# Gates and branches of two groups placed between the steps of the sample scan, and norms beside the up-projections

**Profiler page.** How to read it: one execution, slowest core, us unless ns; L and a number is a source line. 1 busy time by engine, 2 the same in 40 slices (tenths; PEclk the granted TensorE clock), 3 DMA queues, 4 the chain that set the end, 5 groups by cost and what they waited for, 6 DMA issues and landing times.

```text
span 2243.5 us, 38291 instructions; the slowest of 8 cores (2216.8 to 2243.5 us)
## 1 busy us (share of the span) xinstructions
PE 1912.2 (85%) x14255; PEld 1056.0 (47%) x14255; DVE 787.9 (35%) x1413; ACT 765.7 (34%) x1564; POOL 402.5 (18%) x460
## 2 busy tenths in 40 slices
PE   4979978999868888788898873879987999989998
PEld 2434453444425556555567752344433444544443
DVE  2123223142244564564645542322333132232311
ACT  1122233131255455456555530243452221222211
POOL 1010000010112212212232234222332010100101
PEclk9989988999979899899998875889998999989999
DMA  8942042035200000000013075741377520220201
GB/s 155 193 111 71 10 116 85 10 102 125 82 24 23 6 7 30 6 7 15 7 25 24 12 128 153 169 134 43 132 177 162 122 94 1 76 76 1 94 1 57
DMA packets 66012, 160.55 MB, mean 72 GB/s; under 512 B 15395, under 2 KB 33315, under 8 KB 60806
## 3 DMA queue, kind: packets, MB, share of 16 engines
q1 hardware_dynamic: 48886, 107.12, 14.8%
q0 software_dynamic: 16944, 50.97, 13.6%
HBM read 168.37 MB, written 42.65 MB: 94 GB/s over the span
## 4 chain that ended last, share of the span: by engine, by line
PE 70%; DVE 8%; issue 7%; ACT 6%; DMA 5%; POOL 2%; another core or an unknown queue 1%; DVEq 0%; SPq 0%; ACTq 0%; POOLq 0%
PE ps L509 15%; PE ps L512 14%; PE ps L529 13%; PE ps L948 5%; PE ps L598 5%; PE ps L955 2%; PE ps L981 2%; DVE acc L1405 2%; PE ps L757 2%; ACT P L1197 1%; DVE nmax L1538 1%; PE ps L787 1%; PE ps L762 1%; DMA Xn<-x_p 1%; DMA Xr<-x_p 1%
## 5 line engine op out<-in xcount | busy, mean ns | idle before, releaser
L509 PE MATMUL ps<-hT,wup 128*128 128x512 bf16 (+1 forms) x1760 | 372.9, 357 | 32.6 <-DVE hT L1293 20.2
L512 PE MATMUL ps<-hT,wup 128*128 128x512 bf16 (+1 forms) x1760 | 366.3, 352 | 0.0
L529 PE MATMUL ps<-wdn,actT 128*128 128x512 bf16 x1496 | 330.7, 381 | 24.8 <-DMA wdn<-w_down 14.7
L1343 DVE TENSOR_TENSOR actT<-ps,sg 128x512 bf16<-128x512 f32 (+1 forms) x220 | 134.3, 612 | 538.0 <-PE ps L512 498.6
L1684 POOL TENSOR_TENSOR Xr<-Xr,tmp 128x1024 f32<-128x1024 f32 x51 | 119.5, 2344 | 1081.0 <-DVE tmp L1330 1039.4
L1048 ACT ACTIVATE sg<-ps 128x512 bf16<-128x512 f32 (+1 forms) x220 | 117.1, 533 | 501.8 <-PE ps L509 482.0
L509 PEld LDWEIGHTS ps<-hT,wup 128*128 128x128 bf16 x1760 | 163.0, 100 | 204.3 <-issue 44.9
L512 PEld LDWEIGHTS ps<-hT,wup 128*128 128x128 bf16 x1760 | 163.0, 100 | 171.6 <-issue 9.7
L529 PEld LDWEIGHTS ps<-wdn,actT 128*128 128x128 bf16 x1496 | 145.3, 98 | 201.6 <-issue 33.8
L598 PE MATMUL ps<-hB,wfm 128*128 128x512 bf16 (+1 forms) x840 | 188.5, 374 | 14.5 <-ACT acc L1095 5.8
L948 PE MATMUL ps<-hC,wgate 128*128 128x512 bf16 (+1 forms) x640 | 134.9, 355 | 18.6 <-DVE sga L1605 9.4
(11 more groups left out here) (256 smaller groups left out, 2464.0 us busy)
## 6 DMA issues: line engine op xcount, KB each, us to landing
wup<-w_up POOLq DMA_DIRECT2D x22, 1024.0 KB, 17.9
x_d<-Xr SPq DMA_DIRECT2D x34, 512.0 KB, 3.9
Xr<-x_d SPq DMA_DIRECT2D x34, 512.0 KB, 3.6
Xn<-x_d SPq DMA_DIRECT2D x17, 512.0 KB, 5.0
Xn<-x_p SPq DMA_DIRECT2D x16, 512.0 KB, 6.3
Xr<-x_p SPq DMA_DIRECT2D x16, 512.0 KB, 4.3
y_p<-Xr SPq DMA_DIRECT2D x16, 512.0 KB, 2.7
wdn<-w_down POOLq DMA_DIRECT2D x4, 1536.0 KB, 47.7
```

Source lines behind the costliest of these rows:

```text
L509: x = e.matmul(bank(k, b, T), lhsT=k.wup[:, j, 0, c, :], rhs=k.hT[:, c, 0:T], start=(c == 0), stop=(c == 7))
L512: x = e.matmul(bank(k, b + 1, T), lhsT=k.wup[:, j, 1, c, :], rhs=k.hT[:, c, 0:T], start=(c == 0), stop=(c == 7))
L529: x = e.matmul(bank(k, b + hh), lhsT=k.actT[:, j, i * 128:(i + 1) * 128], rhs=k.wdn[:, j, hh * 512:(hh + 1) * 512], start=(j == 0), stop=( ...
L1343: e.tensor_tensor(out=k.actT[:, j, 0:T], in0=bank(k, (i % 3) * 2 + 1, T), in1=k.sg[i % 2][:, 0:T], op=ALU.mult).then_inc(*S['actT'].by(w, ...
```

**Starting point.**

| what | value |
|---|---|
| median of 3 runs | 2236.1 us (2231.96 to 2238.93) |
| the profiled execution | 2245.0 us |
| its span, slowest core (core 1) | 2243.5 us; the cores 2216.8 to 2243.5 us |
| mean granted TensorE clock of the cores | 0.92 to 0.927 |
| PE busy | 1912.2 us (85%) |
| DVE, ACT, POOL busy | 787.9, 765.7, 402.5 us |
| first matmul of the sample scan, first of the merge | at 1355.7 us, at 1417.9 us |
| gates of the first 4-tile group | 1417.9 to 1461.4 us |

**Reference program.**

```python
x = x + 0.5 * rms_norm(swiglu_ffn(rms_norm(x, ffn1_norm_pre), ffn1_w_up, ffn1_w_down), ffn1_norm_post)
h = rms_norm(x, mix_norm_pre)
# z = h @ w_in, split into qa ka va | qkvb | zb | ab bb | ga gb
# oa: attention over the last 128 keys, with a sink per head
# ob: causal conv (4) + silu on qkvb, gated delta net over blocks, gated rms norm
def step(s, xs):                       # the delta net's scan
    v_new = v_u_n - k_cum_n @ s
    o = q_dec_n @ s + qk_n @ v_new
    s = s * g_tot_n + k_dec_n.T @ v_new
m = (sigmoid(ga) * (oa @ w_branch_a) + sigmoid(gb) * (ob @ w_branch_b)) @ w_out
x = x + rms_norm(m, mix_norm_post)
x = x + 0.5 * rms_norm(swiglu_ffn(rms_norm(x, ffn2_norm_pre), ffn2_w_up, ffn2_w_down), ffn2_norm_post)
```

**Change tried.** The merge's half units of the first two groups (tiles 0 to 3 and 4 to 7: 32 half units, hu 0 to 31) become entries of PLAN and are woven evenly between the 18 steps of the sample scan. They use banks 0 and 1 alone, and sigmoid buffers of their own; GpSimd adds their halves there too. A third mT buffer holds a further group, so the outputs through w_out of group 0 follow in the gates of group 2, those of group 1 in group 3's, those of groups 2 and 3 in group 4's. The sample tile's group moves from second to fourth. The scan's o step writes bank 6. The loads of h, oa and ob for the merge are issued during the scan, and the spread of the keys for a head is an entry of its own (after k of the head before).

In the FFNs, the first two tiles of the next group are normed by ScalarE and VectorE beside the up-projections (at up-projection 8 and 11) and transposed after the first half of the first down-projection. At the start, x tiles 2 and 3 are loaded into the buffers Xr, without waiting for Xn. At the merge's end two more banks take outputs, and the order of its last norms and transposes is another. The new rows of the sample's key and value caches leave in 2 transfers in place of 32, and those stores come later in SP's list. The transposes of the mixer's last first-phase tile stand at place 12 of PLAN and not 6.

```diff
-MERGE_GROUPS = [[0, 1, 2, 3], [16], [4, 5, 6, 7], [8, 9, 10, 11], [12, 13, 14, 15]]
+MERGE_GROUPS = [[0, 1, 2, 3], [4, 5, 6, 7], [8, 9, 10, 11], [16], [12, 13, 14, 15]]
+
+FILL = 2
+FILLED = 16 * FILL
 SAMPLE = 16
+
+NORM_AT = (8, 11)
...
+def normed_in(groups, gi, i):
+
+    rest = next_tiles(groups, gi)[2:]
+    return rest if len(groups[gi]) == 1 else rest[i:i + 1]
...
-    for s in ('x0', 'x1', 'v0', 'v1', 'o0', 'k0', 'o1', 'k1', 'x2', 'v2', 'x3', 'o2', 'k2', 'v3', 'o3', 'k3'):
-        plan.append(('S', s[0], int(s[1])))
-    plan += [('D', 'so', SAMPLE), ('D', 'sn', SAMPLE)]
+    steps = ('x0', 'x1', 'v0', 'v1', 'o0', 'k0', 'o1', 'k1', 'x2', 'v2', 'x3', 'o2', 'k2', 'v3', 'o3', 'k3')
+    chain = [('S', s[0], int(s[1])) for s in steps] + [('D', 'so', SAMPLE), ('D', 'sn', SAMPLE)]
+    plan += weave(chain, [('gate', gi, c8, half) for gi in range(FILL) for c8 in range(8) for half in range(2)])
...
+            nxt = next_tiles(FFN_GROUPS, gi)
             for hh in range(2):
                 for j in range(22):
                     if gi == 0 and i == 0 and hh == 0 and j in (0, 6, 12, 17):
@@ -529,7 +555,12 @@
                     x = e.matmul(bank(k, b + hh), lhsT=k.actT[:, j, i * 128:(i + 1) * 128], rhs=k.wdn[:, j, hh * 512:(hh + 1) * 512],
                                  start=(j == 0), stop=(j == 21))
                 x.then_inc(*S['out_mm'].by(w, n, hh))
-            pe_norm_transposes(q, k, w, next_tiles(FFN_GROUPS, gi, i))
+                if hh == 0 and i == 0:
+                    pe_norm_transposes(q, k, w, nxt[:2], nxt)
+                elif hh == 0:
+                    pe_norm_transposes(q, k, w, normed_in(FFN_GROUPS, gi, i - 1), nxt)
+            if nt == 1:
+                pe_norm_transposes(q, k, w, normed_in(FFN_GROUPS, gi, 0), nxt)
...
     elif step == 'o':
         q.wait_ge(*S['qd'].at(d))
-        if h == 0:
-            q.wait_ge(*S['spec'].at(NDENSE - 1))
-            q.wait_ge(*S['spec'].at(NDENSE - 2))
+
+        q.wait_ge(*S['vnew'].at(d, h + 1 if h == 0 else h))
         for b in range(16):
             cols = slice(8 * b, 8 * b + 8)
-            e.matmul(k.ps[:, 1, h * 128 + 8 * b:h * 128 + 8 * b + 8], lhsT=k.Ssb[j][:, b, :], rhs=k.qd[0][:, h, cols],
+            e.matmul(k.ps[:, 6, h * 128 + 8 * b:h * 128 + 8 * b + 8], lhsT=k.Ssb[j][:, b, :], rhs=k.qd[0][:, h, cols],
                      start=(b == 0), stop=False)
-        q.wait_ge(*S['vnew'].at(d, h))
-        x = e.matmul(k.ps[:, 1, hcol(h)], lhsT=k.vnew[:, h, :], rhs=k.QKd[0][:, h, :], start=False, stop=True)
+        x = e.matmul(k.ps[:, 6, hcol(h)], lhsT=k.vnew[:, h, :], rhs=k.QKd[0][:, h, :], start=False, stop=True)
...
+def gate_bank(hu):
+
+    return 0 if hu < FILLED else (hu - FILLED) % 3 * 2
+
+
+def pe_gate(q, k, gi, c8, half):
+
+    e, S = q.e, k.sig
+    nt, sl = len(MERGE_GROUPS[gi]), gi % 2
+    T = nt * 128
+    hu = (gi * 8 + c8) * 2 + half
+    b = gate_bank(hu)
+    if c8 == 0 and half == 0:
+        q.wait_ge(*S['hC_in%d' % sl].at(gi))
+    if gi == 0:
+        q.wait_ge(*S['wmrg_in%d' % (c8 // 2)].at(1))
+    if hu == 0:
+        q.wait_ge(*S['spec'].at(NDENSE - 1))
+        q.wait_ge(*S['spec'].at(NDENSE - 2))
+    elif hu < FILLED:
+        q.wait_ge(*S['sgate'].at(hu - 1))
+    elif hu < FILLED + 3:
+        q.wait_ge(*S['mm'].at(FILLED - 1))
+        q.wait_ge(*S['state'].at(3))
+        q.wait_ge(*S['oln'].at(SAMPLE))
+    else:
+        q.wait_ge(*S['mm'].at(hu - 3))
+    for c in range(8):
+        x = e.matmul(bank(k, b, T), lhsT=k.wgate[:, 2 * c8 + half, c, :], rhs=k.hC[sl][:, 0:nt, c, :],
+                     start=(c == 0), stop=(c == 7))
+    x.then_inc(*S['gate_mm'].by('g', hu))
+    if c8 == 0:
+        q.wait_ge(*S['oC_in%d' % sl].at(gi, 1))
+    if 0 < hu < FILLED:
+        q.wait_ge(*S['mm'].at(hu - 1))
+    src = k.oaC[sl] if half == 0 else k.obC[sl]
+    for c in range(4):
+        x = e.matmul(bank(k, b + 1, T), lhsT=k.wbr[:, 2 * c8 + half, c, :], rhs=src[:, 0:nt, c, :],
+                     start=(c == 0), stop=(c == 3))
+    x.then_inc(*S['gate_mm'].by('b', hu))
+
+
+def outputs_at(gi, c8):
+
+    if gi == 2 and c8 % 2 == 1:
+        return [(0, c8 // 2)]
+    if gi == 3 and c8 % 2 == 1:
+        return [(1, c8 // 2)]
+    if gi == 4 and c8 % 2 == 1:
+        return [(2, c8 // 2)] + ([(3, 0)] if c8 == 7 else [])
+    return []
...
-    hu = 0
-    for gi, tiles in enumerate(MERGE_GROUPS):
-        nt, sl = len(tiles), gi % 2
-        T = nt * 128
-        q.wait_ge(*S['hC_in%d' % sl].at(gi))
+    for gi in range(FILL, 5):
         for c8 in range(8):
-            if gi == 0:
-                q.wait_ge(*S['wmrg_in%d' % (c8 // 2)].at(1))
             for half in range(2):
-                b = (hu % 3) * 2
-                if hu >= 3:
-                    q.wait_ge(*S['mm'].at(hu - 3))
-                for c in range(8):
-                    x = e.matmul(bank(k, b, T), lhsT=k.wgate[:, 2 * c8 + half, c, :], rhs=k.hC[sl][:, 0:nt, c, :],
-                                 start=(c == 0), stop=(c == 7))
-                x.then_inc(*S['gate_mm'].by('g', hu))
-                if c8 == 0:
-                    q.wait_ge(*S['oC_in%d' % sl].at(gi, 1))
-                src = k.oaC[sl] if half == 0 else k.obC[sl]
-                for c in range(4):
-                    x = e.matmul(bank(k, b + 1, T), lhsT=k.wbr[:, 2 * c8 + half, c, :], rhs=src[:, 0:nt, c, :],
-                                 start=(c == 0), stop=(c == 3))
-                x.then_inc(*S['gate_mm'].by('b', hu))
-                hu += 1
-            if gi > 0 and c8 % 2 == 1 and c8 // 2 < len(MERGE_GROUPS[gi - 1]):
-                pe_output(q, k, gi - 1, c8 // 2, 6)
+                pe_gate(q, k, gi, c8, half)
+            for g, i in outputs_at(gi, c8):
+                pe_output(q, k, g, i, 6)
     q.wait_ge(*S['mm'].at(78))
-    pe_norm_transposes(q, k, 2, [0, 1])
-    pe_output(q, k, 4, 0, 6)
-    pe_norm_transposes(q, k, 2, [2, 3])
-    for i in range(1, 4):
-        pe_output(q, k, 4, i, 6 if i % 2 == 0 else 4)
+    pe_norm_transposes(q, k, 2, [0, 1], [0, 1, 2, 3])
+    for i in range(4):
+        pe_output(q, k, 4, i, LAST_OUT[i])
+        if i == 1:
+            pe_norm_transposes(q, k, 2, [2, 3], [0, 1, 2, 3])
+
+
+def merged(k, gi):
+    return k.mT[gi % 3]
+
+
+
+LAST_OUT = (6, 2, 4, 6)
...
+            if i in (NORM_AT[0], NORM_AT[1]) and NORM_AT.index(i) < len(next_tiles(FFN_GROUPS, gi)):
+                act_norm(q, k, w, next_tiles(FFN_GROUPS, gi)[NORM_AT.index(i)])
...
+def pool_gate(q, k, gi, c8):
+    e, S = q.e, k.sig
+    T = len(MERGE_GROUPS[gi]) * 128
+    hu = (gi * 8 + c8) * 2
+    if gi == 0 and c8 == 0:
+        q.wait_ge(*S['oaS'].at(1))
+    if gi == 1 and c8 == 0:
+        q.wait_ge(*S['small_out'].at('sample'))
+    a, b = gate_buffers(k, hu)
+    q.wait_ge(*S['mm'].at(hu + 1))
+    if gi >= 3 and c8 == 0:
+        q.wait_ge(*S['out_mm'].at(1, first(MERGE_GROUPS, gi - 3) + 3, 1))
+    e.tensor_tensor(out=merged(k, gi)[:, c8, 0:T], in0=a[:, 0:T], in1=b[:, 0:T], op=ALU.add).then_inc(*S['mT'].by(gi, c8))
...
+def norm_source(k, w, n):
+
+    return k.Xr if w == 0 and n in (2, 3) else k.Xn
+
+
+def norm_loaded(k, w, n):
+    S = k.sig
+    return S['Xr_in%d' % (n % 2)].at('norm', n) if w == 0 and n in (2, 3) else S['Xn_in%d' % (n % 2)].at(w, n)
...
+        e.dma_start(out=k.nk_s[:, 120:128, :], in_=k.kvout[:, 0:128]).then_inc(*out.by('nk'))
+        e.dma_start(out=k.nv_s[:, 120:128, :], in_=k.kvout[:, 128:256]).then_inc(*out.by('nv'))
         for b in range(16):
-            e.dma_start(out=k.nk_s[b, 120:128, :], in_=k.kvout[8 * b:8 * b + 8, 0:128]).then_inc(*out.by('nk', b))
-            e.dma_start(out=k.nv_s[b, 120:128, :], in_=k.kvout[8 * b:8 * b + 8, 128:256]).then_inc(*out.by('nv', b))
...
-        elif p[0] == 'S' and p[1] == 'x' and p[2] == 0:
-            sp_merge_load(q, k, 0)
+        elif p[0] == 'S' and p[1] == 'x' and p[2] < 2:
+
+            if p[2] == 0:
+                q.wait_ge(*S['ob'].at(SAMPLE - 1))
+            else:
+                q.wait_ge(*S['yw'].at(SAMPLE, levels(SAMPLE)))
+            sp_merge_load(q, k, p[2])
+        elif p[:4] == ('gate', 1, 1, 0):
+            sp_merge_load(q, k, 2)
+        elif p[0] == 'S' and p[1] == 'v' and p[2] == 2:
+            sp_specials(q, k, 4, 0)
```

More of the change, by code:

```diff
@@ L238, in declare @@
     k.KQV, k.qT, k.zsT = [], [], []
+    slot0 = r.at
     for i in range(2):
@@ L363, in weave, with next_tiles @@
     return [v for _, _, v in sorted(out, key=lambda y: y[:2])]
-def next_tiles(groups, gi, i):
+def next_tiles(groups, gi):
     if gi + 1 >= len(groups):
         return []
-    n, m = len(groups[gi]), len(groups[gi + 1])
-    base = sum(len(g) for g in groups[:gi + 1])
-    return [base + j for j in range(m) if j * n // m == i]
+    base = first(groups, gi + 1)
+    return list(range(base, base + len(groups[gi + 1])))
+def normed_in(groups, gi, i):
+    rest = next_tiles(groups, gi)[2:]
+    return rest if len(groups[gi]) == 1 else rest[i:i + 1]
 def first(groups, gi):
```

(128 more changed lines are left out.)

121 lines of the change are left out of this document (57 added, 64 removed).

**Forecast.** The prediction took TensorE as the bound (busy 1912.2 of 2243.5 us), with about 331 us idle to win from; 33 + 12 + 15 + 3 = 63 us, less about 8, gave 55 us: 2181 us, range 2150 to 2215.

**After the run.** Run time stayed within half a per cent, down by 0.3%.

| kernel | median, us | ratio to the kernel before, 95% interval |
|---|---|---|
| before | 2239.4 (12 runs) | |
| changed | 2233.9 (12 runs, from 2225.4) | 0.997 [0.9957, 0.9983] |
| changed, timed again (11 runs) | 2245.2 beside 2239.8 of before | 1.0004 [0.9978, 1.003] |

55 us were forecast and about 5 came.

A forecast was written before the change was run, and what follows sets the result against it.

The forecast's parts named there:

- the last term of the sum: Across the kernel: about 8 us taken off for new waits on post-norms, transfers pulled into a busy DMA stretch, and banks.
- Sample scan with the 32 half units: Scan plus two groups, about 155 us: 110 us of PE work and some 14 us of waits left, gain 33 us.
- the rival of the prediction in which gates in the scan cost double: Scan: clock stays near 0.53, gate units cost twice 2.59 us, scan part loses some 50 us; ends near 2256 us; slower 0.05.
- The one-tile group: Merge gates: its units waited 2.92 us four times for the product; running beside other outputs gains 12 us.
- FFN norms beside the up-projections: FFNs: of 24.2 us waits for normed tiles outside the first 60 us, norms beside up-projections recover about 15.
- Start: Kernel start: the earlier start loads gain perhaps 3 us of PE's waits for normed tiles.

**Why the prediction was wrong.**

The main cause of the measured outcome: the change did save time, about 70 us on the mean of the cores, most of it by the filled scan and the earlier norms, and about 63 us of that came back behind them. Work that had been hiding transfers was moved away from them, and norms whose x tile comes late were put into the middle of an in-order list. In the parts of the merge that now follow the scan, PE idled 24 us more for the same work and was busy 11 us longer at it, at a lower granted clock. Moving the two norms of the FFNs' first groups from places 8 and 11 to 18 and 20, and nothing else, took the mean of the cores from about 2220 to 2200 us; with two edits more to the order of transfers it stood at 2187.

The step that failed is the last term of the sum, 8 us to be taken off "for new waits on post-norms, transfers ... and banks". It measured 63 us: 35 in the merge and 28 in the FFNs, where the prediction counted the earlier norms as pure gain.

By terms, in means of the cores in one profiled execution each (2229.0 to 2221.3 us, a gain of 7.7):

- Sample scan with the 32 half units (a gate and a branch matmul group each), 33 us forecast, 23 measured. Scan and half units took 155.7 us before, as the prediction counted, and 132.4 after. Its own terms, 110 us of work and 14 of waits, give 31 us and not 33. Inside the scan the forecast was right: the waits for the spread keys fell from 31.6 to 8.6 us, and the clock rose from 0.53 to 0.93, against the rival of the prediction in which gates in the scan cost double. What was missed stands ahead of it. The first half unit is placed before the scan's first step and waited 17.2 us on core 7 for h of its tiles (hC). Its load stands in SyncE's list behind the store of the sample tile's attention output, was issued at 1330.7 us and landed at 1341, while the scan's own inputs were ready at 1329.6. So about 12 of the 17.2 us are that placement.
- The one-tile group, 12 us forecast from four waits of 2.92 us; none gained. The kernel before has three such waits, the changed one four of 2.93 us. The wait comes from two half units of 1 us beside one post-norm, and a neighbour of other tiles doesn't change that.
- FFN norms beside the up-projections, 15 us forecast. Behind the first groups the FFNs gained 37.9 us (20.1 and 17.8): only PE's waits for the normed tiles (hb) were counted, and those for the transposed ones (hT), 20.2 us in the kernel before, fell to 5.9, with a clock of 1.00 in place of 0.98 in the second FFN from 1780 to 2200 us. In the first groups these norms cost 27.6 us (10.4 and 17.2). There the x tile comes from DRAM while FFN weights fill the DMA engines (busy share 1.0 in both waits): in the second FFN it landed 27.5 us after its issue, and ScalarE and VectorE stopped at it, with the Silus that PE needs behind it in their lists. With these norms at places 18 and 20 the two stretches fell by 32 us. About 5 of the 20.1 us go with the delay: once FFN1's first group runs undelayed, PE waits that much longer for the down-projection's weights.
- Start, 3 us forecast, 6.4 measured here and 2.1 to 4.8 in the profiles of the six experiments, which start alike: all four x tiles come before the weights.
- New waits, 8 us forecast. In the FFNs 27.6 us as said. In the merge 35 us: the scan gave 23, yet the part from the last attention matmul to FFN2 grew from 347.8 to 359.6 us. What is left of that part without the scan and the 32 half units, the same work in both kernels, took 192 us before and 227 after; PE idled 28.5 us of it before and 52.2 after. The rest, 11 us, are slower matmuls: from 1470 to 1680 us the granted clock is 0.86 to 0.90 and not 0.93 to 0.95, and gates and output matmuls, the same in number, took 142.9 and 75.4 us in the whole kernel, not 134.9 and 68.8.

The mixer up to the scan took 2.9 us less; this was not forecast, and no run explains it.

Two causes of the merge's new waits were tried. The gates of the first two groups had been the cover under which the w_out weights (wo), the post-norm's weights (gpost), the residual and 3 MB of FFN2 weights were loaded: before, wo was issued at 1428.8 us and needed at 1464. With the gates in the scan it is issued at 1462.5 and needed 11 us later, beside everything else. gpost landed after 6.6 us on core 1 of the kernel before, where it was issued 3.6 us ahead of the bulk, after 22 to 36 us in the changed kernel, and after 13 to 18 with the 3 MB issued later. And the loads of FFN2's first norms kept their place in SyncE's list, behind the store of tile place 9, but the new order of the groups put that tile's output two column blocks later; issued behind place 7, PE's wait of 8 to 12 us went away on all eight cores. Alone, the two edits took the part from the scan to FFN2 from 359.6 to 349.9 and 355.0 us, and with the late norms to 341.0. That is 19 of the 35 us. The others stay open: with all three edits PE still waited on core 2 for normed tiles at the merge's end (11.6 us), for a post-norm ahead of an output (4.7), for wo (4.1) and behind the last half unit of the scan (3.1), and none of these was tried.

With the FFNs' norms put back as they were and all else of the change left in, the kernel took 2244.5 us beside 2239.75 of the kernel before: the scan and merge side alone brings nothing.

What kept three edits, forecast at 45 us, at 33 is in the main the granted clock: in the profile 98 us busy of 100 at 0.81 on six of eight cores, where the other two had 1.00. These two ended 45 us sooner than the same two cores of the changed kernel. About 6 us more were PE's longer waits for down-projection weights in FFN1 (13.3 us and not 7.1).
The two edits to transfers are shown by their waits and their part of the kernel, not by times of their own: alone, their ratios (0.9956 and 0.9993) can't be told from that of the changed kernel. The 17.2 us wait for hC ahead of the scan was not tried.

**What to carry to other kernels.**

Before independent work is moved into a hole, list what that work was hiding where it stood: transfers issued at its start and needed at its end lose their cover, and have to be issued earlier or thinned. In an in-order list, an instruction goes where its input is surely there, not where there is room; a norm with an x tile from DRAM, placed between the Silus that feed TensorE, stopped TensorE for 18.9 us here because the tile was late. A store or load whose place in SyncE's list is a tile number has to be moved when the tile order changes.

**What the runs showed of the hardware.**

The granted clock of single cores fell to between 0.75 and 0.86 for stretches of 100 us and more, in the changed kernel and in four of its variants, at other places and on other cores each time, with PE 98% busy or with 15 us of waits in 100. The clock records of these traces show what it is: a level of 0.8125 on pairs of cores (0 and 1, 2 and 3, 4 and 5, 6 and 7), the two of a pair within 0.4 us of each other, counted from each core's own start. From its first record to its last it covers 159 to 162 us on every core that has it, 24 cores in five profiles: from 1485 us on four cores with the late norms, from 85 us on four with the later weights, from 1646 to 1655 us on six with all three edits. Means below it are this level mixed with stretches at 0.5, means above it windows that it covers in part. It ends by itself with PE still busy, as on core 0 with all three edits:

```profile
1655.00:1815.00 160.00, 157.71 (x618) 66.91 (x629) 35.59 (x61) 37.23 (x71) 16.70 (x11) 0.81 0.49 121
1820.00:1900.00 80.00, 78.62 (x366) 35.92 (x372) 16.23 (x25) 18.17 (x32) 2.34 (x1) 1.00 0.02 7
```

The profiles of the kernel before, of the changed kernel the first time and of the one with the old FFN norms have no such stretch; one execution of each is too few to say that a kernel avoids it.

Since the metric is the slowest of eight cores, such a stretch on any of them hides an edit of 10 us: taking PE's wait of 9.2 us away moved the mean over cores by 3 to 5 us and the time by nothing that can be measured. The cores without it tell more. Against the same cores of the changed kernel's first profile they ended 0.8 us sooner in that kernel's second profile (4 cores), 24.7 with the late norms (4), 13.8 with the later weights (4), 23.5 with the earlier norm loads (2) and 45.2 with all three edits (2). These are few cores, and the cores of the changed kernel's first profile differ by up to 22 us among themselves, so only the size of these gains is to be read from them.
